# Seven block products instead of eight in the last quarter of the down product of four feed-forward stages

### What does this kernel compute?

```python
def swiglu(u, w_gate, w_up, w_down):          # u: 256 x 1024
    return (silu(u @ w_gate) * (u @ w_up)) @ w_down   # w_down: 2816 x 1024

x = layer_norm(ALPHA * x + gate * (0.5 * swiglu(modulated(x), ...)))
```

### Which lines change?

Quarter 3 of each feed-forward stage is made by `fast` too. It takes banks 6 and 7, its three chunks 9, 10 and 11 get weight sums, and `combined(3)` is run ahead of `product(6)`. Two of the new weight sums stand ahead of the wait for quarter 2 on DVE, one behind that quarter's products. The partial sums `SUMS` move from the buffer `X`, which holds the token sums of the first chunks, to `SIL`.

```diff
-FAST_CHUNKS = 3 * len(DOWN_KT)
+FAST_CHUNKS = DOWN_CHUNKS
@@ plan_units
-            plan(f"{tag}_y3", 7, full=("down_done", q.down0 + DOWN_CHUNKS), free=last_free)
+            x = plan(f"{tag}_y3", 6, full=("down_done", q.down0 + DOWN_CHUNKS), free=last_free)
+            plan(f"{tag}_y3b", 7, full=x.full, free=last_free)
@@ buffers
-        SUMS = X[:, 0:2, :], X[:, 2:4, :]
+        SUMS = SIL[:, 0], SIL[:, 1]
@@ TensorE, down(p, c)
-                    if p < 3:
-                        if c == 0:
-                            open_bank(f"{tag}_y{p}b")
-                        a = uses[f"{tag}_y{p}"].bank
-                        half = DOWN_KT[c] // 2
-                        ins = fast((a, a + 1), w, down_sums(i)[:, :, 0:half], down_t(c)[:, :, 0:half], HIDA, k0, half,
-                                   q.sum0 + q.n + i, first=c == 0, last=z)
-                    else:
-                        for kt in range(DOWN_KT[c]):
-                            for m in range(2):
-                                ins = mm(y_of(6 + m), w[:, kt, m * P:(m + 1) * P], HIDA[:, k0 + kt, :],
-                                         start=c == 0 and kt == 0 and m == 0, stop=z and kt == DOWN_KT[c] - 1 and m == 1)
+                    if c == 0:
+                        open_bank(f"{tag}_y{p}b")
+                    a = uses[f"{tag}_y{p}"].bank
+                    half = DOWN_KT[c] // 2
+                    ins = fast((a, a + 1), w, down_sums(i)[:, :, 0:half], down_t(c)[:, :, 0:half], HIDA, k0, half,
+                               q.sum0 + q.n + i, first=c == 0, last=z)
@@ DVE, layer_norm
-                    y = HID[:, 0, kt % 2, :] if ffn and kt < 6 else y_of(kt)
+                    y = HID[:, 0, kt % 2, :] if ffn else y_of(kt)
@@
-                        for i in range(6, FAST_CHUNKS):
+                        for i in range(6, 9):
@@
                 link(tt_(AXS[:, 4:8], AXS[:, 4:8], over(MEAN[:, :], 4), SU))
+                if ffn:
+                    down_weight_sums(ffn, 9)
+                    down_weight_sums(ffn, 10)
                 full(f"{ytag}2")
                 combined(2)
                 product(4)
                 freed(product(5), f"{ytag}2")
+                if ffn:
+                    down_weight_sums(ffn, 11)
                 wait(dve, uses[f"{ytag}2"].free)
@@
                     mods(f"{ffn}_end", 0, MODS[f"{ffn}_end"][2])
                 full(f"{ytag}3")
+                combined(3)
                 product(6).then_inc(S("centered"), 1)
```

### What does the profiler show before the change?

How to read it: one execution, slowest core, us unless ns; L and a number is a source line. 1 busy time by engine, 2 the same in 40 slices (tenths; PEclk the granted TensorE clock), 3 DMA queues, 4 the chain that set the end, 5 groups by cost and what they waited for, 6 DMA issues and landing times.

```text
span 2207.6 us, 33834 instructions
## 1 busy us (share of the span) xinstructions
PE 2081.2 (94%) x13690; PEld 1589.3 (72%) x13690; DVE 1317.8 (60%) x2428; ACT 313.9 (14%) x599; POOL 196.3 (9%) x244
## 2 busy tenths in 40 slices
PE   6999899989999998999999889999999998889997
PEld 3577774433333336999888687999899985679996
DVE  4667443312111116788747677989788875657774
ACT  2033111111111111000013420000100012610000
POOL 0000012222322210000000000000000000000000
PEclk9999899999999999999999999999999998999998
DMA  9865649999999998666664103767576743124540
GB/s 372 314 229 209 261 167 413 412 386 405 400 403 352 407 390 337 234 244 230 230 248 143 49 1 140 270 219 265 199 271 219 263 165 108 39 77 172 172 158 34
DMA packets 92971, 530.15 MB, mean 240 GB/s; under 512 B 24236, under 2 KB 24492, under 8 KB 33296
## 3 DMA queue, kind: packets, MB, share of 16 engines
q1 hardware_dynamic: 58176, 413.49, 48.6%
q0 software_dynamic: 33776, 112.24, 14.1%
q10 hardware_dynamic: 864, 2.25, 0.3%
HBM read 619.11 MB, written 24.12 MB: 291 GB/s over the span
## 4 chain that ended last, share of the span: by engine, by line
PE 82%; DMA 9%; DVE 7%; issue 1%; SPq 1%; ACT 1%; DVEq 0%
PE ps L1337 32%; PE ps L1234 9%; DMA ring<-in_exp_up 5%; PE ps L1269 5%; PE ps L1062 4%; PE ps L1487 4%; PE ps L1392 3%; PE ps L925 3%; PE ps L1355 3%; PE ps L951 2%; PE ps L1466 2%; DMA ring<-in_exp_down 1%; PE ps L1207 1%; DMA ring<-moe_rows 1%; PE ps L1733 1%; DVE ring L2298 1%
## 5 line engine op out<-in xcount | busy, mean ns | idle before, releaser
L1337 PEld LDWEIGHTS ps<-h,ring 128*128 128x128 f32 x4480 | 500.9, 192 | 0.2
L1337 PE MATMUL ps<-h,ring 128*128 128x128 f32 x4480 | 500.9, 275 | 0.0
L2298 DVE TENSOR_TENSOR ring<-ring 128x512 f32<-128x512 f32 (+4 forms) x416 | 355.4, 873 | 15.0 <-issue 3.5
L1234 PE MATMUL ps<-ring,h 128*64 128x512 f32 (+1 forms) x1536 | 302.8, 609 | 17.9 <-DMA ring<-in_exp_up 16.5
L1234 PEld LDWEIGHTS ps<-ring,h 128*64 128x64 f32 (+1 forms) x1536 | 100.2, 132 | 207.2 <-issue 205.9
L2382 DVE SCALAR_TENSOR_TENSOR ring<-ring,ada_acc 128x1024 f32<-128x1024 f32 x152 | 179.6, 1222 | 45.0 <-DMA ring<-in_mod_w 33.0
L2692 DVE COPY hidden<-ps 128x256 f32<-128x256 f32 x42 | 17.8, 425 | 272.7 <-PE ps L1246 272.7
L1337 PE MATMUL ps<-ring 128*128 128x128 f32 x1464 | 166.7, 275 | 0.0
L1337 PEld LDWEIGHTS ps<-ring 128*128 128x128 f32 x1464 | 165.4, 192 | 0.2
L1269 PE MATMUL ps<-ring,hidden 128*64 128x512 f32 (+1 forms) x768 | 153.4, 598 | 1.8 <-DVE hidden L2692 1.7
L2173 POOL DMA_DIRECT2D ring<-in_mod_w x72 | 38.7, 538 | 1011.2 <-DVE ring L2382 734.8
(11 more groups left out here) (474 smaller groups left out, 2456.8 us busy)
## 6 DMA issues: line engine op xcount, KB each, us to landing
ring<-in_exp_up SPq DMA_DIRECT2D x128, 1024.0 KB
ring<-in_mod_w POOLq DMA_DIRECT2D x72, 1024.0 KB, 6.7
ring<-in_exp_down SPq DMA_DIRECT2D x64, 1024.0 KB
ring<-in_ffn_gate SPq DMA_DIRECT2D x44, 1024.0 KB, 4.8
ring<-in_ffn_up SPq DMA_DIRECT2D x44, 1024.0 KB, 6.3
ring<-in_ffn_down SPq DMA_DIRECT2D x32, 1024.0 KB, 4.9
ring<-in_ada_late POOLq DMA_DIRECT2D x16, 1024.0 KB, 5.7
ring<-in_hyb_in SPq DMA_DIRECT2D x16, 1024.0 KB, 6.6
```

Source lines behind the costliest of these rows:

```text
L1234: last = mm(b[z * e:z * e + z, :], xt[:, 2 * half + k // 2, k % 2, z * e:z * e + z], w[:, k, :], start=half == 0 and k == 0, stop=half == ...
L1337: ins = mm(dst, a[:, kt, :], b[:, kt, :], start=first and n < 2 and kt == 0, stop=last and n > 4 and kt == half - 1)
L2298: return V.tensor_tensor(out_, a, b, op)
```

### How fast was the old version?

| | us |
|---|---|
| median of 3 runs | 2209.15 (2206.78 to 2210.1) |
| profiled execution, its own time | 2209.37 |
| its span, first to last instruction | 2207.6 |
| TensorE busy, weight loads busy | 2081.2, 1589.3 |
| DVE busy | 1317.8 |
| ACT busy, POOL busy | 313.9, 196.3 |

### What was predicted before the run?

The handover from TensorE's last product to DVE at each feed-forward stage's end was taken to set the time. DVE lateness, transfer and clock terms less ffn3's gain summed to +12.9 us, hence 2222.0 us, range 2213 to 2227.

### Faster or slower?

The kernel now needs 0.67% more time.

The changed kernel takes 2220.55 us (median of 8 runs, 2217.16 to 2232.05), the kernel before 2208.56 in the same comparison. The ratio is 1.0067, 95% interval 1.0051 to 1.0083: 0.7% slower, 12 us by the medians. The profiled execution has a span of 2219.1 us against 2207.6.

What follows compares the result with a forecast made beforehand.

Steps and rivals of the forecast that it cites:

- TensorE's quarter: Quarter 3 on TensorE in each feed-forward stage: seven products take 17.20 us, ending 1.8 us earlier than the plain form.
- ffn3: Last feed-forward stage, without modulation items: DVE still waits for TensorE, and the mean is read 0.82 us earlier.
- Weight sums: New DVE sums for chunks 9 to 11: together 2.25, 3.94 and 5.81 us of lateness in ffn0 to ffn2.
- The third transfer: Third modulation item's transfer at the ends of ffn0 to ffn2 hangs on DVE's progress; 6.0 us, saving 0.5, 0.3, 0.1.
- The clock: TensorE's clock falls in the new gap before its last small matmuls: +0.8, +1.6, +1.6 us in ffn0 to ffn2.
- The sum: All four feed-forward stages together: 2.25, 4.77, 6.69 and -0.82 us, +12.9 us in all.
- A: Rival: modulation items don't hold quarter 3's combine, all stages do as ffn3; -3.3 us, 2205.9, chance 0.06.
- B: Rival: as forecast, but TensorE's clock stays up in the new gaps; +8.9 us, 2218.0, chance 0.20.
- C: Rival: DVE's lateness is partly absorbed and only ffn2 loses; about +2.3 us, 2211.5, chance 0.07.
- D: Rival: seven products aren't cheaper on TensorE, quarter 3 keeps its 19.0 us or more; 2224, chance 0.03.

Runs made afterwards that it cites:

- no_end_before: Kernel before with the three modulation items at the ends of ffn0, ffn1 and ffn2 left out; 2206.56 us, ratio 0.9997.
- before_third_late: Kernel before with the third modulation item of each block moved behind the next input; 2209.16 us, ratio 1.0001.
- gap_filled: Changed kernel with eleven useless matmuls filling TensorE's gap at the ends of ffn1 and ffn2; 2217.49 us, ratio 1.0046 to the kernel before.
- no_end_after: Changed kernel with the modulation items at the ends of ffn0, ffn1 and ffn2 left out; 2206.81 us, ratio 0.9992 to the kernel before.
- third_item_late: Changed kernel with only the third modulation item of each block moved behind the next input; 2206.96 us, ratio 1.0001 to the kernel before.

### Why was the prediction right?

2222.0 was forecast and 2220.55 measured, and the mechanism is the forecast one: the combine of quarter 3 stands behind a transfer that starts when DVE gets to it. Step by step:

- **TensorE's quarter.** Right: DVE finds quarter 3 ready 29.27 - 12.07 = 17.20 us after quarter 2 in ffn3, as forecast.
- **ffn3.** -0.82 forecast, -0.52 measured. The handover after the combine is 3.87 us (2199.71 to 2203.58), not 3.57: the part behind the products was put at 0.6 us and is 0.90. TensorE's first small matmul, after 1.01 us of idleness, started 0.54 us ahead of the second instead of 0.43, so the second started 0.20 us after the products' end at 2202.68, and its row is 0.59 us long, where I had taken the spacing, 0.43.
- **Weight sums.** 2.75 and 2.21 us, as taken. How late they make the combine of quarter 2 I had read from single waits: 0, 1.7 and 3.6 us. It was 0, 3.8 and 1.6. The slack that I subtracted isn't a constant. In ffn1 it was 3.86 us in the trace of before, and 2.00 and 2.15 in the two other kernels without the sums (no_end_before, before_third_late). It hangs on another transfer: the last mod item ahead of quarter 1's combine. In the trace of before DVE waited 0 us for it in ffn1 and 1.94 in ffn2, in the changed kernel 1.53 (at 1540.20) and 0. These are its rows, ffn2 of before and ffn1 of the changed kernel:

```profile
1762.71 1.22 DVE L2382 SCALAR_TENSOR_TENSOR ring<-ring,ada_acc 128x1024 f32<-128x1024 f32 x1 [1.94 <-DMA ring<-in_mod_w]
```

```profile
1540.20 1.23 DVE L2377 SCALAR_TENSOR_TENSOR ring<-ring,ada_acc 128x1024 f32<-128x1024 f32 x1 [1.53 <-DMA ring<-in_mod_w]
```

From quarter 1's combine to a late one of quarter 2 it takes 12.76 to 12.78 us in every trace with the sums, so this wait is handed on in full. The two errors cancelled, and that was luck: +2.1 us in ffn1 and -2.0 in ffn2.
- **The third transfer.** Forecast 6.0 us from issue to landing, measured 5.0, 5.1 and 7.6, inside the bounds of 5.1 and 7.5 but for a tenth; again the sum was nearly right (17.7 against 18.0) and the parts weren't, also by luck. The start of the quarter-3 combine, forecast at 31.6, 33.3 and 35.2 from the shift, was at 30.5, 34.5 and 34.7.
- **The clock.** +0.8, +1.6, +1.6 forecast, 0.6, 1.5, 1.7 measured, and shown by gap_filled.
- **The sum.** By stages +2.25, +4.77, +6.69, -0.82 = 12.9 forecast; +1.33, +6.18, +6.63, -0.52 = 13.6 measured. The parts of the measured one: DVE later than TensorE's quarter by 1.26 + 5.18 + 5.41 = 11.85 us, the clock 3.9, less 4 x 0.52 gained.
- **The rivals.** A (the mods don't hold) is what no_end_after and third_item_late make of the kernel, with 2.1 us gained in the stages instead of A's 3.3, and no gain that the time shows. B (clock stays up) is out. C (lateness absorbed) is out at the stage ends. D (seven products aren't cheaper) is out by the 17.20 us.

The scatter between executions has a place too. From ffn0's shift to that of the hybrid mixer behind it the ten traces have either 290.0 to 291.0 us (seven of them) or 294.1 to 294.5 (three), with and without the change. From 190 to 240 us behind ffn0's shift the granted clock is 0.90 in all seven and 0.80 in all three; here before and no_end_before:

```profile
1242.28:1292.28 50.00, 42.75 (x269) 0.90 0.01 1
```

```profile
1237.00:1287.00 50.00, 44.02 (x240) 0.80 0.00 1
```

What decides between the two stays open.

### What carries over to other kernels?

Slack on a second engine is only slack if nothing in its queue waits for something that the engine itself sets off. Look for a wait whose transfer is issued by this engine's own progress: work put ahead of it is handed on, however idle the engine looks (DVE was at 60%). Before adding such work, move the item that triggers the transfer forward or the item that waits behind the handover; here a change of order alone was worth 9.3 of 13.6 us by the stage ends, and moving one item behind the handover all of it. Read slack from several executions where it comes from a wait for a transfer. And before a difference of a few us is put down to an edit, compare the granted clock over the same matmuls elsewhere: here it moved two stretches by about 4 us each.

### What did the runs show of the hardware?

The granted clock can fall while TensorE is at work. In ffn0 of the changed kernel TensorE was idle for 2.27 us, took up its last small matmuls at 1083.89 at full clock, and fell to 1.2 GHz in the middle of them:

```profile
1084.00:1085.00 1.00, 1.00 (x5) 1.00 0.93 393
1085.00:1086.00 1.00, 1.00 (x5) 0.54 0.97 410
1086.00:1087.00 1.00, 0.52 (x2) 0.50 1.16 492
```

And it can rise when the work is over. In ffn1 the four matmuls from 1576.80 to 1580.4 ran at half speed, the clock came up at their end, stayed up over idle time and was down again when the next stage's first matmul started at 1585.28:

```profile
1579.00:1580.00 1.00, 1.00 (x4) 0.50 0.06 25
1580.00:1581.00 1.00, 0.37 (x2) 0.99 0.00 0
1582.00:1583.00 1.00, 0.00 (x0) 1.00 0.00 0
1584.00:1585.00 1.00, 0.00 (x0) 0.50 0.00 0
```

So in ffn1 the short burst between two gaps had the full clock neither for itself nor for what followed, while 4.9 us of useless matmuls in the gap kept it for the burst (gap_filled, 1.00 in its windows above), though TensorE was still idle for 1.52 and 2.67 us behind them.
